# Expert mixer of a decoder trunk: the token row in PSUM, four trunk banks, and the sums of v split by columns

### What is the reference?

```python
# DEPTH 1, SEQ 512, D_MODEL 1024, PEER_HEADS 8, PEER_TOPK 16, PEER_EXPERTS 16384, all float32
h = x
h = h + hybrid_mixer(rmsnorm(h, g_mix), ...)              # latent attention and retention
h = h + memory_cross_attention(rmsnorm(h, g_xattn), ...)
h = h + peer_ffn(rmsnorm(h, g_ffn), ...)
out = rmsnorm(h, g_final)

def peer_ffn(a, w_pq, sub_keys, u_experts, v_experts):
    ...                                    # two top-16 lists of 128 keys, top-16 of their 256 sums
    expert = i1 * PEER_KEYS + i2           # per token and head: 16 rows of a table of 16384
    gate = jax.nn.softmax(best_s, axis=-1)
    def one_block(args):                   # tb: 128 tokens x 1024; eb, gb: 128 x 8 x 16
        tb, eb, gb = args
        u = u_experts[eb]
        act = jax.nn.gelu(jnp.einsum('thkd,td->thk', u, tb), approximate=False)
        w = (gb * act).astype(tb.dtype)
        return jnp.einsum('thk,thkd->td', w, v_experts[eb])
```

### What does the change do?

The token row lies in PSUM banks 4 and 5 for every block. Each of the 16 v rows of a head is now halved: VectorE adds up columns 512 to 1023 in bank 7, and TensorE columns 0 to 511 in bank 6, with one matmul instead of two; TensorE's half waits for VectorE's, and frees the slot. ScalarE writes 16 diagonals per head instead of 8, in 8 buffers. The trunk rotates through banks 0 to 3, and the attention's output tile takes one of these four while it is open. The full diff:

```diff
--- before.py
+++ after.py
@@ -43,13 +43,12 @@
 W_SLOTS = 4
 ROWS = 12
 UNROLL = 3
-BANKS = 5
+BANKS = 4
+TOKEN_BANK = 4
 SUM_BANK = 6
 HEAD_STEPS = 2 * TOPK + 1
-DVE_PICKS = [k for k in range(TOPK) if k % 2 == 0]
-PE_PICKS = [k for k in range(TOPK) if k not in DVE_PICKS]
-DVE_ROWS = TOPK + len(DVE_PICKS)
-PE_ROWS = len(PE_PICKS)
+HALF = D // 2
+DIAGS = 8
 PE_LAG = 5
 EARLY = 8
 FINAL_FROM = NBLK * PH - 2
@@ -295,13 +294,13 @@
 
         psum = ctx.enter_context(nc.psum_tensor("psum", [P, 8, 512], F32))
         banks = [psum[:, k, :] for k in range(8)]
-        t_psum = psum[:, 0:2, :].rearrange("p a b -> p (a b)")
-        h_psum = psum[:, 2:4, :].rearrange("p a b -> p (a b)")
+        t_psum = psum[:, TOKEN_BANK:TOKEN_BANK + 2, :].rearrange("p a b -> p (a b)")
+        low_sum = banks[SUM_BANK]
+        high_sum = banks[SUM_BANK + 1]
 
 
         cst = sb("cst", [P, CONST_W])
         h_sb = sb("h_sb", [P, NBLK, D])
-        t_cur = sb("t_cur", [P, D])
         g_rows = sb("g_rows", [P, D])
         g_cols = sb("g_cols", [P, len(GAINS), DC])
         w_ring = sb("w_ring", [P, W_SLOTS, DC * CW])
@@ -318,7 +317,7 @@
         mem_t = rows[:, 2 + MT:4 + MT, :].rearrange("p a (c n) -> p (a c) n", n=MEM)
         stage_u = sb("stage_u", [P, TOPK], U32)
         stage_v = sb("stage_v", [P, TOPK], U32)
-        diag = sb("diag", [P, PE_ROWS, P])
+        diag = sb("diag", [P, DIAGS, P])
         dots = sb("dots", [P, TOPK])
         acts = sb("acts", [P, TOPK])
         pick_w = sb("pick_w", [P, TOPK])
@@ -437,8 +436,9 @@
         expert_ready = Signal(sem("expert_ready"))
         stage_step = sem("stage_step")
 
-        dve_used = sem("dve_used")
-        pe_used = sem("pe_used")
+        dotted = sem("dotted")
+        high_summed = sem("high_summed")
+        low_summed = sem("low_summed")
         diag_ready = sem("diag_ready")
         sum_taken = Signal(sem("sum_taken"))
         row_claimed = sem("row_claimed")
@@ -461,13 +461,17 @@
 
         @block.tensor
         def _(pe):
+            held = []
+
             def open_tile(name, long_lived=False):
 
+                k = turn[0] % BANKS
+                if k in held:
+                    turn[0] += 1
+                    k = turn[0] % BANKS
+                turn[0] += 1
                 if long_lived:
-                    k = BANKS
-                else:
-                    k = turn[0] % BANKS
-                    turn[0] += 1
+                    held.append(k)
                 if uses[k]:
                     pe.wait_ge(bank_free[k], uses[k])
                 uses[k] += 1
@@ -477,16 +481,13 @@
             def expert_step(head, step, start=False, stop=False):
 
                 k = step - TOPK - 1
-                if k not in PE_PICKS:
+                if k < 0:
                     return
-                nth_pick = PE_PICKS.index(k)
                 s = head.slot(TOPK + k)
-                pe.wait_ge(diag_ready, head.times(PE_ROWS, nth_pick + 1))
-                pe.wait_ge(row_in[s], head.landed(TOPK + k))
-                for i in range(2):
-                    ins = pe.matmul(banks[SUM_BANK + i][:, :], diag[:, nth_pick, :],
-                                    rows[:, s, i * 512:(i + 1) * 512], start=start, stop=stop)
-                ins.then_inc(pe_used, 1)
+                pe.wait_ge(diag_ready, head.times(TOPK, k + 1))
+                pe.wait_ge(high_summed, head.times(TOPK, k + 1))
+                pe.matmul(low_sum[:, :], diag[:, k % DIAGS, :], rows[:, s, 0:HALF], start=start, stop=stop)\
+                    .then_inc(low_summed, 1)
 
             place = [0]
             later = []
@@ -494,7 +495,7 @@
             def experts(steps):
                 for at_step in steps:
                     n, step = divmod(at_step, HEAD_STEPS)
-                    start = n % PH == 0 and step == TOPK + 1 + PE_PICKS[0]
+                    start = n % PH == 0 and step == TOPK + 1
                     if start and n:
                         pe.wait_ge(sum_taken.sem, n // PH)
                     expert_step(Head(n), step, start, n % PH == PH - 1 and step == 2 * TOPK)
@@ -670,6 +671,7 @@
                                                 v_mla[:, c, i, :], start=c == 0, stop=c == b)
                             if i == H - 1:
                                 ins.then_inc(to.full[0], 1)
+                                held.clear()
                         if h < H:
                             hook(g)
 
@@ -903,15 +905,14 @@
 
                 k = step - TOPK - 1
                 if step == TOPK:
-                    act.wait_ge(dve_used, head.times(DVE_ROWS, DVE_ROWS + TOPK))
+                    act.wait_ge(dotted, head.times(TOPK, 2 * TOPK))
                     nc.scalar.activation(acts[:, :], dots[:, :], ACT.Gelu).then_inc(gelu_ready, 1)
                     act.wait_ge(gelu_ready, head.times(1, 1))
                     act.wait_ge(weights_ready, head.times(1, 1))
-                elif k in PE_PICKS:
-                    nth_pick = PE_PICKS.index(k)
-
-                    act.wait_ge(pe_used, head.times(PE_ROWS, nth_pick + 1))
-                    nc.scalar.activation(diag[:, nth_pick, :], ident, ACT.Copy, scale=pick_w[:, k:k + 1])\
+                elif k >= 0:
+
+                    act.wait_ge(low_summed, head.times(TOPK, k + 1 + TOPK - DIAGS))
+                    nc.scalar.activation(diag[:, k % DIAGS, :], ident, ACT.Copy, scale=pick_w[:, k:k + 1])\
                         .then_inc(diag_ready, 1)
 
             place = [0]
@@ -1215,31 +1216,29 @@
 
             def expert_step(head, b, step):
 
-                tokens = t_psum if b * PH >= loop_from else t_cur[:, :]
-                sums = h_psum if b * PH >= loop_from else h_sb[:, b, :]
                 if step < TOPK:
                     s = head.slot(step)
                     dve.wait_ge(row_in[s], head.landed(step))
-                    nc.vector.tensor_tensor_reduce(out=rows[:, s, :], in0=rows[:, s, :], in1=tokens, scale=1.0,
+                    nc.vector.tensor_tensor_reduce(out=rows[:, s, :], in0=rows[:, s, :], in1=t_psum, scale=1.0,
                                                    scalar=0.0, op0=ALU.mult, op1=ALU.add,
-                                                   accum_out=dots[:, step:step + 1]).then_inc(dve_used, 1)
+                                                   accum_out=dots[:, step:step + 1]).then_inc(dotted, 1)
                 elif step == TOPK:
                     dve.wait_ge(gelu_ready, head.times(1, 1))
                     if not (isinstance(head.turn, int) and head.at == 0):
-                        dve.wait_ge(diag_ready, head.times(PE_ROWS, 0))
+                        dve.wait_ge(diag_ready, head.times(TOPK, 0))
                     if isinstance(head.turn, int):
                         g_n = gate[:, head.at, :]
                     else:
                         g_n = gate[:, bass.ds(head.times(1, 0), 1), :].rearrange("p a k -> p (a k)")
                     nc.vector.tensor_tensor(pick_w[:, :], acts[:, :], g_n, ALU.mult).then_inc(weights_ready, 1)
                     dve.wait_ge(weights_ready, head.times(1, 1))
-                elif step - TOPK - 1 in DVE_PICKS:
+                else:
                     k = step - TOPK - 1
                     s = head.slot(TOPK + k)
                     dve.wait_ge(row_in[s], head.landed(TOPK + k))
-                    nc.vector.scalar_tensor_tensor(sums, rows[:, s, :], pick_w[:, k:k + 1], sums,
-                                                   ALU.mult, ALU.add).then_inc(dve_used, 1)
-                    dve.wait_ge(dve_used, head.times(DVE_ROWS, DVE_ROWS + TOPK + DVE_PICKS.index(k) + 1))
+                    nc.vector.scalar_tensor_tensor(high_sum, rows[:, s, HALF:], pick_w[:, k:k + 1], high_sum,
+                                                   ALU.mult, ALU.add).then_inc(high_summed, 1)
+                    dve.wait_ge(high_summed, head.times(TOPK, k + 1))
 
             place = [0]
 
@@ -1257,13 +1256,9 @@
 
             def take_sum(b):
 
-                dve.wait_ge(pe_used, PE_ROWS + (b + 1) * PH * PE_ROWS)
-                if b * PH >= loop_from:
-                    link(nc.vector.tensor_tensor(h_sb[:, b, :], h_sb[:, b, :], h_psum, ALU.add))
-                for i in range(2):
-                    hb = h_sb[:, b, i * 512:(i + 1) * 512]
-                    link(nc.vector.tensor_tensor(hb, hb, banks[SUM_BANK + i][:, :], ALU.add),
-                         sum_taken if i else dve_step)
+                link(nc.vector.tensor_tensor(h_sb[:, b, HALF:], h_sb[:, b, HALF:], high_sum, ALU.add))
+                dve.wait_ge(low_summed, TOPK + (b + 1) * PH * TOPK)
+                link(nc.vector.tensor_tensor(h_sb[:, b, 0:HALF], h_sb[:, b, 0:HALF], low_sum, ALU.add), sum_taken)
 
             def expert_tokens(b):
 
@@ -1272,10 +1267,8 @@
                 else:
                     dve.wait_ge(g_rows_in, 16)
                 n = norm_no[("ffn", b)]
-                tokens = t_psum if b * PH >= loop_from else t_cur[:, :]
```

(15 more changed lines are left out.)

### Where does the old version spend its time?

How to read it: one execution, slowest core, us unless ns; L and a number is a source line. 1 busy time by engine, 2 the same in 40 slices (tenths; PEclk the granted TensorE clock), 3 DMA queues, 4 the chain that set the end, 5 groups by cost and what they waited for, 6 DMA issues and landing times. The chain is left out here.

```text
span 2023.8 us, 17789 instructions
## 1 busy us (share of the span) xinstructions
PE 1253.7 (62%) x4342; PEld 815.3 (40%) x4342; DVE 1421.1 (70%) x3046; ACT 372.9 (18%) x916; POOL 1176.9 (58%) x1092
## 2 busy tenths in 40 slices
PE   7899889665437576887767776555544334334443
PEld 6588777533224243655544554333321111111111
DVE  1213412699898997777666768888898998776676
ACT  4421122111112233121112212011011110001101
POOL 0000000377566777765767776777777777777774
PEclk9899899877768787988878888787776667777777
DMA  6232333699889889989999999999999999999997
GB/s 225 85 125 85 113 106 107 222 352 344 281 286 321 302 329 384 351 319 361 355 370 340 384 364 377 336 345 328 335 336 341 331 318 393 410 408 401 393 415 313
DMA packets 165981, 621.92 MB, mean 307 GB/s; under 512 B 23184, under 2 KB 23440, under 8 KB 156944
## 3 DMA queue, kind: packets, MB, share of 16 engines
q0 software_dynamic: 147456, 536.94, 70.9%
q1 hardware_dynamic: 18448, 84.06, 11.2%
HBM read 618.83 MB, written 2.10 MB: 307 GB/s over the span
## 5 line engine op out<-in xcount | busy, mean ns | idle before, releaser
L487 PE MATMUL psum<-rows,diag 128*128 128x512 f32 x1024 | 550.2, 688 | 573.7 <-ACT diag L914 382.5
L1561 POOL DMA_INDIRECT rows<-in_u_experts,stage_u x512 | 583.7, 1140 | 224.2 <-issue 134.1
L1561 POOL DMA_INDIRECT rows<-in_v_experts,stage_v x512 | 571.0, 1115 | 215.5 <-issue 134.5
L487 PEld LDWEIGHTS psum<-rows,diag 128*128 128x128 f32 x1024 | 216.2, 222 | 873.2 <-issue 395.3
L1223 DVE CUSTOM_DVE_ANT_0 rows<-rows,t_cur 128x1024 f32<-128x1024 f32 x384 | 451.8, 1224 | 53.3 <-DMA rows<-in_u_experts,stage_u 48.9
L1240 DVE SCALAR_TENSOR_TENSOR h_sb<-rows,pick_w,h_sb 128x1024 f32<-128x1024 f32 x192 | 246.8, 1286 | 57.2 <-DMA rows<-in_v_experts,stage_v 50.9
L1554 POOL COPY stage_u<-expert 128x16 uint32 (+1 forms) x32 | 11.7, 366 | 388.5 <-DVE expert L1334 388.4
L565 PE MATMUL psum<-a_t,w_ring 128*128 128x256 f32 x768 | 173.1, 385 | 8.9 <-DVE a_t L1187 4.8
L1223 DVE CUSTOM_DVE_ANT_0 rows<-rows,psum 128x1024 f32<-128x1024 f32 x128 | 154.5, 1220 | 15.1 <-DMA rows<-in_u_experts,stage_u 12.2
L565 PEld LDWEIGHTS psum<-a_t,w_ring 128*128 128x128 f32 x768 | 147.8, 193 | 34.0 <-issue 14.1
L551 PE MATMUL psum<-w_ring,a_t 128*128 128x256 f32 (+1 forms) x704 | 151.1, 376 | 3.6 <-DVE a_t L1187 3.3
(11 more groups left out here) (151 smaller groups left out, 1264.0 us busy)
## 6 DMA issues: line engine op xcount, KB each, us to landing
w_ring<-in_w SPq DMA_DIRECT2D x70, 1024.0 KB, 6.9
rows<-in_u_experts,stage_u POOLq DMA_INDIRECT x512, 6.2
rows<-in_v_experts,stage_v POOLq DMA_INDIRECT x512, 6.2
w_ring<-in_w SPq DMA_DIRECT2D x4, 576.0 KB, 5.1
h_sb<-in_x SPq DMA_DIRECT2D x4, 512.0 KB, 5.8
out<-h_sb SPq DMA_DIRECT2D x4, 512.0 KB, 5.6
w_ring<-in_w SPq DMA_DIRECT2D x2, 640.0 KB, 9.4
rows<-in_mem SPq DMA_DIRECT2D x2, 512.0 KB, 14.3
```

The costliest lines, as they stand in the source:

```text
L487: ins = pe.matmul(banks[SUM_BANK + i][:, :], diag[:, nth_pick, :], rows[:, s, i * 512:(i + 1) * 512], start=start, stop=stop)
L1561: nc.gpsimd.indirect_dma_start(rows[:, s, :], None, table[0], bass.IndirectOffsetOnAxis(ap=stage[:, k:k + 1], axis=0)).then_inc(row_in[s], 16)
```

### What were the times without the change?

| | |
|---|---|
| median of 3 runs | 2036.86 us (2035.51 to 2039.48) |
| profiled execution, its span | 2026.03 us, 2023.8 us |
| busy, share of the span | DVE 70%, PE 62%, POOL 58%, ACT 18% |
| gathers (`software_dynamic`) | 536.94 MB of 621.92 MB moved |
| DVE busy in 1400 to 1600 us | 175.24 us of 200 |
| gather issues in 1450 to 1500 us | 32, at 329 GB/s |
| gather issues in 1700 to 1750 us | 40, at 419 GB/s |

### Did it help?

New time over old: 0.9938, so faster.

The changed kernel takes 2020.91 us (median of 6 executions, 2017.1 to 2023.15) against 2032.72 us of the kernel before in 6 (2028.66 to 2039.48): ratio 0.9938, 95% interval 0.9915 to 0.9961, 11.8 us less. The profiled execution of after took 2021.52 us, close to its median; that of before took 2026.03 us, 6.7 us under its own median, so that the two traces are closer together than the kernels are.

A forecast was written before the change was run, and what follows sets the result against it. Beside the trunk VectorE, the busiest engine, was taken to set the pace, waiting for rows that GpSimd gathers too slowly; from 2036.9 us, -65 + 45 + 10 - 15 = -25 us gave 2012 us, range 1968 to 2050.

The forecast's parts named there:

- The main cause: Beside the trunk, dot products with the token row in PSUM let GpSimd issue a gather every 1.25 us, not 1.99.
- About 65 of these 93 us go: From 350 to 1680 us, VectorE's waits for rows, 48.3 us for v and 45.0 for u, shrink by about 65.
- The price of the split: VectorE's sixteen half rows per head cost 12 us instead of 10.3, with waits 1.9 more: 45 us over 24 heads.
- The last eight heads gain nothing from the token row: They already had the token row in PSUM; VectorE waits for DMA there and absorbs the split's extra work.
- Ten us for the four banks: Four trunk banks, one held in attention, cost some 10 us in the first 350 us and in the second group.
- The step that failed: Inside the trunk, TensorE waits less for rows, which gives back perhaps 15 us.

### Why was the prediction right in sum, and where its terms missed?

The forecast was 2012 us with a range of 1968 to 2050; 2020.91 us came out, 11.8 us less than before (2032.72) where 25 were forecast (from 2036.9, the median of the first three executions). The main cause was forecast rightly. The sizes of the four terms were not, and their errors largely cancelled; that the sum came this close is partly luck.

**The main cause, as forecast: GpSimd's gathers are no longer held up by VectorE's dot products.** With the token row in SBUF most gathers issued beside them took 1.99 us, with it in PSUM 0.94 us; all gathers of u in the stretch from 450 to 1670 us took 1205 ns in the mean before and 945 after. With the trunk in four banks and the token row in PSUM, but the v rows still shared out whole between the two engines, the kernel took 1982.57 us, ratio 0.9768 (0.9739 to 0.9797); with the trunk in four banks and nothing else changed it took 2033.24 us. VectorE's waits for rows (from 450 us to the last block) fell between these two from 99.4 to 47.3 us. The Trainium skill, "SBUF — State Buffer", section "Who interferes with whom", states that a VectorE instruction with two SBUF inputs contends with a GpSimd instruction that reads SBUF, and that one with at most one SBUF input outside the two-port modes does not; the 1.99 and 0.94 us fit this if issuing a gather reads SBUF, but no run here shows which of GpSimd's accesses is the one that is blocked. The same section infers that a `tensor_tensor`, which takes only the read interface of the shared pair, does not hold up the issue of a transfer, since descriptor generation needs the write interface; the dots here also have two SBUF inputs, and for these gathers the 1.99 us speak against carrying that inference over to them.

**"About 65 of these 93 us go": the waits fell by that much, the time did not.** 93.3 us of waits for rows became 29.4 us, 63.9 less. Only some 52 us of this belong to the token row, which by itself saved about 50 us of time. The rest is no gain, presumably because VectorE, with more to do, came to its rows later: with the split on top of the token row its waits for rows beside the trunk fell from 50.8 to 32.7 us, and its idle time there did not fall (195.7 and 197.3 us).

**The price of the split, forecast at 45 us over 24 heads: VectorE's work was sized right, its cost in time was not.** VectorE does 16 half rows per head at 756 ns instead of 8 whole ones at 1286 ns, 24 x (12.10 - 10.29) = 43 us more, and from the kernel with whole rows and the token row in PSUM to the full change its busy time beside the trunk rose by 45.2 us (1061.21 to 1106.42). In these two traces the stage grew by 46.8 us (1256.90 to 1303.70). Over all executions, though, the whole split cost 35 us (ratios 0.9768 and 0.9938), and some 9 of these belong to the chain told below. That the rest is VectorE's fixed time per instruction was shown apart: with VectorE's eight whole rows merely written as two instructions each, the kernel rose from 1982.57 to 2010.22 us (26 us by the ratios, 0.9768 and 0.9896). So the term belongs in the sum with about 26 us; not all of VectorE's extra work was on the path. The Trainium skill, "Vector Engine (DVE) Microarchitecture Reference", section "Measured stream behaviour on trn2", gives 1.0417 ns per column and about 75 ns per instruction after overlap. The slope here agrees, (1286 - 756) / 512 = 1.035 ns; the extra of a second instruction was 0.20 us without a wait between the halves (1.51 us per row in two instructions, 1.31 in one), more than that figure.

**The last eight heads gain nothing from the token row: held.** With four trunk banks they took 343.2 us without the token row's move and 343.5 with it. In the full change they took 340.3 against 343.1 before: VectorE was busy 12.1 us longer there (251.34 and 263.46), and its waits for rows fell from 74.0 to 61.1 us, so the extra work disappeared in them.

**Ten us for the four banks: too much.** Four banks and nothing else came out at a ratio of 1.001 (0.9993 to 1.0027), some 2 us and not distinct from none.

**The step that failed: TensorE inside the trunk was to wait less for rows and give back 15 us.** No row of the trace of before stood behind this size. With the token row alone in PSUM TensorE did wait less for rows (43.5 to 15.4 us, 450 to 1670 us), but VectorE's waits other than for rows stayed (106.3 and 107.7 us), so nothing came back through them. In the full change it cost time. TensorE takes its half of every row only after VectorE's, 16 times per head, and the trunk's matmuls stand behind it in the same queue: before its sums of v TensorE waited 365.6 us, 342.4 of them for VectorE's half, against 340.0 in the kernel before. VectorE's waits other than for rows rose from 97.9 to 121.8 us, those for the scores of the keys alone from 14.5 to 26.8. In the full change with TensorE's half started on the row's arrival the waits for these scores fell to 17.6 us, TensorE's waits before its sums to 355.9 us (355.3 of them for the diagonals), and the kernel took 2009.86 us instead of 2020.91. So the term belongs in the sum with about +9 us in place of -15; the intervals of the two ratios (0.9893 and 0.9938) allow 1 to 17.

The forecast sum was -65 + 45 + 10 - 15 = -25 us; with the sizes that the runs give it is -50 + 26 + 2 + 9 = -13 us. In one line: the token row is worth about -50 us and the split about +35 us, of which some 9 us are the chain through TensorE and most of the rest VectorE's time per instruction; the net of -12 us is what is left of a gain four times as large.

### What carries over to other kernels?

Where GpSimd issues gathers beside VectorE, look at the duration of the gathers next to each kind of VectorE instruction: if they double beside one with both inputs in SBUF, move one of its inputs to PSUM. Once the waits this caused are gone, VectorE itself sets most of the pace, and its extra instructions are paid for (each whole row summed in two instructions: 27.4 us more busy, 27.7 us more time; the full split: 45.2 us more busy, about 35 us more time): share work between engines by whole rows, and cut rows into columns only where neither engine is near its limit. When one change has several parts that pull in opposite directions, time each by itself; here a part was worth four times the whole.

### What was not expected of the hardware?

Beside sums of v with every tensor in SBUF, gathers took up to 1.67 us, and beside half sums with their total in PSUM 0.94 us; yet others in the kernel before passed at 0.93 to 1.10 us beside such whole sums (1563.8 to 1569.1 us), so something more than the kind of instruction decides, and no run here shows what. The parts of the change do not simply add up: the split costs 11 us where GpSimd is held up and 35 us where it is not.
